# A ring of raw weight buffers with four units in place of eight, in a four-layer block in float32

### Which function is being tuned?

```python
def first_block(x, ...):
    for layer in range(DEPTH):                    # DEPTH = 2
        y = _mla_mixer(...) if layer % 2 == 0 else _mlstm_mixer(...)
        x = _layernorm(ALPHA * x + y, ln_w[layer], ln_b[layer])
    return x

def hgrn2_layer(x, norm_w, w_in, lb, out_norm_w, w_out):
    h = rmsnorm(x, norm_w)
    proj = h @ w_in                               # 2048 x 8192
    ...
    return x + (o.astype(x.dtype) @ w_out)        # 2048 x 2048

def shared_kv(x, norm_w, w_kvf, f_bias, k_norm_w):
    h = rmsnorm(x, norm_w)
    kvf = h @ w_kvf                               # 2048 x (2 * 2048 + 16)
    ...

def fox_layer(x, norm_w, w_in, q_norm_w, out_norm_w, w_out, k, v, F):
    h = rmsnorm(x, norm_w)
    proj = h @ w_in                               # 2048 x 4096
    ...
    return x + (o.astype(x.dtype) @ w_out)

def reference(x, positions, ...):
    x = first_block(x, ...)
    return second_block(x, ...)                   # hgrn2_layer, shared_kv, fox_layer
```

### Which lines change?

The ring `wraw` has four places instead of eight. The semaphores `w_loaded` are four, a load waits for the low part of the unit four before it, and 16 KB of each partition's on-chip memory are no longer used. Everything that is taken from `RAW` follows.

```diff
 COLS = 512
 KU = 2
-RAW = 8
+RAW = 4
 SPLIT = 4
```

### What did one profiled run look like?

One profiled execution on the slowest core, in us unless ns is written; L12 is line 12 of the kernel. 1 busy time (PEld: TensorE's weight loads), 2 busy tenths in 40 slices (PEclk: granted clock), 3 DMA queues, 4 the chain that ended last, 5 costly groups with the idle time before them and its releaser, 6 DMA issues.

```text
span 1823.9 us, 24555 instructions
## 1 busy us (share of the span) xinstructions
PE 1809.8 (99%) x8959; PEld 1526.8 (84%) x8959; DVE 1269.9 (70%) x1717; ACT 942.8 (52%) x1310; POOL 37.8 (2%) x116
## 2 busy tenths in 40 slices
PE   8999999999999999999999999999999999999999
PEld 7899998888888888887888888888878888888887
DVE  6676766588557755767887878787776556577764
ACT  4545554455465545636655545554445444565542
POOL 2000000000000004000000000000000000000000
PEclk9999999999999999999999999999999999999999
DMA  8555454668789887575554555544767776555453
GB/s 294 160 178 149 139 174 156 206 180 185 175 153 213 172 178 184 185 241 163 166 181 151 163 182 149 175 154 155 233 176 229 218 219 208 162 161 162 159 167 114
DMA packets 175068, 326.74 MB, mean 179 GB/s; under 512 B 16824, under 2 KB 24912, under 8 KB 174208
## 3 DMA queue, kind: packets, MB, share of 16 engines
q1 hardware_dynamic: 173840, 321.04, 61.3%
q10 hardware_dynamic: 576, 4.19, 0.6%
q0 software_dynamic: 560, 0.26, 0.1%
HBM read 319.68 MB, written 5.77 MB: 178 GB/s over the span
## 4 chain that ended last, share of the span: by engine, by line
PE 97%; DVE 1%; ACT 1%; issue 1%; DMA 0%; DVEq 0%
PE acc L366 28%; PE acc L368 27%; PE acc L367 27%; PE ps L615 2%; PE ps L2847 2%; PE ps L463 1%; PE acc L332 1%; PE acc L333 1%; PE acc L331 1%; PE ps L648 1%; DVE wlo L299 1%; ACT whi L284 1%; PE acc L349 0%; PE acc L350 0%; PE acc L353 0%
## 5 line engine op out<-in xcount | busy, mean ns | idle before, releaser
L299 DVE TENSOR_TENSOR wlo<-wraw,whi 128x1024 fp32r<-128x1024 f32 x579 | 699.1, 1223 | 335.3 <-ACT whi L284 332.5
L284 ACT ACTIVATE whi<-wraw 128x1024 fp32r<-128x1024 f32 x579 | 599.8, 1052 | 362.5 <-PE acc L368 330.2
L366 PE MATMUL acc<-whi,ta_hi 128*128 128x512 f32 x1664 | 659.7, 396 | 4.8 <-DVE wlo L299 2.7
L368 PE MATMUL acc<-whi,ta_lo 128*128 128x512 f32 x1664 | 649.2, 390 | 0.0
L367 PE MATMUL acc<-wlo,ta_hi 128*128 128x512 f32 x1664 | 647.8, 389 | 0.0
L366 PEld LDWEIGHTS acc<-whi,ta_hi 128*128 128x128 f32 x1664 | 312.6, 188 | 71.3 <-issue 4.1
L368 PEld LDWEIGHTS acc<-whi,ta_lo 128*128 128x128 f32 x1664 | 312.3, 188 | 66.7
L367 PEld LDWEIGHTS acc<-wlo,ta_hi 128*128 128x128 f32 x1664 | 312.8, 188 | 62.1
L366 PE MATMUL acc<-whi,tb_hi 128*128 128x512 f32 x576 | 228.2, 396 | 0.0
L368 PE MATMUL acc<-whi,tb_lo 128*128 128x512 f32 x576 | 224.8, 390 | 0.0
L367 PE MATMUL acc<-wlo,tb_hi 128*128 128x512 f32 x576 | 224.4, 390 | 0.0
(11 more groups left out here) (331 smaller groups left out, 1618.1 us busy)
## 6 DMA issues: line engine op xcount, KB each, us to landing
wraw<-in_ml_w_in SPq DMA_DIRECT2D x129, 512.0 KB, 5.9
wraw<-in_a_w_in SPq DMA_DIRECT2D x128, 512.0 KB, 3.8
wraw<-in_kv_w SPq DMA_DIRECT2D x64, 512.0 KB, 4.3
wraw<-in_b_w_in SPq DMA_DIRECT2D x64, 512.0 KB, 4.3
wraw<-in_mla_w_in SPq DMA_DIRECT2D x49, 512.0 KB, 4.6
wraw<-in_mla_w_out SPq DMA_DIRECT2D x32, 512.0 KB, 3.9
wraw<-in_ml_w_out SPq DMA_DIRECT2D x32, 512.0 KB, 4.6
wraw<-in_a_w_out SPq DMA_DIRECT2D x32, 512.0 KB, 4.0
```

Source lines behind the costliest of these rows:

```text
L284: nc.scalar.activation(unit_of(whi, n, SPLIT, w), unit_of(wraw, n, RAW, w), ACT.Copy).then_inc(w_high, 1)
L299: nc.vector.tensor_tensor(unit_of(wlo, n, SPLIT, w), unit_of(wraw, n, RAW, w), unit_of(whi, n, SPLIT, w).bitcast(F32), ALU.subtract).then_ ...
L366: nc.tensor.matmul(o, xh, wh, start=first, stop=False)
L368: m = nc.tensor.matmul(o, xl, wh, start=False, stop=end)
```

### How fast was the old version?

| | before |
|---|---|
| time, median of 3 runs | 1825.59 us (1825.57 to 1825.61) |
| span of the profiled execution | 1823.9 us |
| TensorE matmul busy | 1809.8 us (99%) |
| VectorE busy | 1269.9 us (70%) |
| ScalarE busy | 942.8 us (52%) |
| DMA moved | 326.74 MB, mean 179 GB/s |
| granted TensorE clock | 0.9 or more of full in every slice |

### What happened to the run time?

New time over old: 1.0148, so slower.

With four places the kernel takes 1851.87 us (1851.11 to 1855.73, 4 runs) against 1825.60 us before (4 runs): ratio 1.0148, 95% interval [1.0136, 1.0161], so 26.3 us slower.

The account below looks back on a forecast made before the run. The prediction took TensorE to bound the kernel and added 8 us in l2_out, 3 us in l1 and 1 us elsewhere: 1825.6 + 12 = 1837.6 us. It forecast 1837 us, between 1830 and 1849.

Parts of the forecast that it names:

- TensorE sets the end: Whole kernel: TensorE makes 97% of the chain that ended last and bounds the kernel; the change removes no work.
- the returns through DRAM: In l2_out, round trips through `squares` tied to load numbers come later; TensorE idles 3.4 and about 4.5 us, sum 8 us.
- chunk 0: In l2_out, its return follows load 28 and lands about 1313.7; VectorE waits 6.3 us, TensorE idles 3.4 us.
- chunk 1: In l2_out, its return follows load 30, wanted behind unit 27: 3.1 us more lateness, about 4.5 us idle.
- 1 us for everything outside the returns and the `l1` stretch: Elsewhere in the kernel: most loads land in 4 to 6 us and stay hidden although issued 10.9 us later; 1 us.
- the stretch of `l1`: From 520 to 600 us, `in_ml_w_in` loads land in 9.7 us against some 8 us available; 3 us lost.
- The sum: Whole kernel: 8 us in l2_out, 3 us in l1 and 1 us elsewhere, 12 us added to 1825.6 us.

### Why the prediction of 1837 us was wrong

- **The main cause.** Halving the ring issued every load four units later, and three transfers had less slack than that: the load of the 64-column gate weights (16.8 us from issue to landing, 16.6 before, and issued 17.7 us later), and two returns through DRAM that stand at fixed places in the same in-order queue. Putting the narrow load and the round trips back to their old moment with four places took 1828.6 us, against 1851.9 with the change and 1825.6 before; with eight places, holding back only the narrow load and the three loads of `l2_out` behind which those round trips stand (26, 28 and 30) took 1847.6. So 22 to 23 of the 26 us are the stalls of TensorE at these three transfers, with the half clock that followed them.
- **Right: TensorE sets the end, and no work is removed.** I said that TensorE bounds the kernel. VectorE and ScalarE are as busy as before, and idle time of TensorE is paid in full: each matmul's start after, less its start before, grows along the kernel and never falls by more than 0.1 us.
- **Right in kind, near in size: the returns through DRAM.** I forecast that VectorE would wait 6.3 us for chunk 0 and 3.1 us more for chunk 1, and TensorE 3.4 and 4.5 us, together 8 us. VectorE waited 8.1 and 4.7 us, TensorE 5.3 and 3.2 us. The returns were slower than the median I used: up to 5.9 and 6.3 us where I had 3.9, and the last return of chunk 0 had taken 5.9 us before the change too. The 8 us agree with the 8.5 us of idle TensorE by luck: one stall was put too short (3.4 us) and the other too long (4.5 us). A consumer that waits for the last of four transfers should be costed with the maximum of their landing times.
- **The step that failed: the sum had 1 us for everything outside the returns and the `l1` stretch.** I wrote that most loads land in 4 to 6 us and stay hidden, and that a load is issued 10.9 us later. The upper figure is a median over 129 loads of one matrix; the one that matters is the single narrow load, which lands in 16.6 us and was issued 17.7 us later. Its 16.6 us stood in the view of line 1039 before (11.3/12.9/16.6 us for the four loads from 359 us). The check that was missing is short: issue moves from 359.5 to the end of the low part four units ahead, 377.1 in the trace before; plus 16.6 is 393.7; ScalarE wanted it at 380.4. It gives 13.3 us of lateness (ScalarE waited 13.8), of which the split units in hand cover all but 8.0. With the clock behind it this one load cost 10.3 us.
- **The term that was missing: the clock.** Each stall was priced at its length. In or just behind each the granted clock went from 1.00 to 0.50, and some of the work behind it was done at that level, which cost 2.2, 2.5 and 1.7 us: 6.4 us on 16.5 us of stalls, nearly two fifths more. The Trainium skill, page "TensorE: Matmul & The Clock Gate", section "What's actually happening", says that the throttled state is the default and activity releases it; the 0.50 to 0.57 in the windows at the three stalls agree.
- **Right: the stretch of `l1`.** I put 3 us there, because loads that land in 9.7 us stand against some 8 us of slack. It cost 3.1 us in the trace of the change, 3.0 us when it was the only loss left, and 3.8 and 4.0 us in the traces with only the narrow load or only the round trips put back. ScalarE waited 33 times for the loads of `ml_w_in`, 41 us in all, and the split units hid most. The landing time itself was a little shorter with at most four loads under way: it went from 9.7 us (27 loads, 520 to 600 us) to 8.6 us (24 loads, 540 to 612 us); whether the one is the reason for the other was not tested.
- **The sum.** 8 + 3 + 1 = 12 us was forecast. Between the traces of before and after, 8.8 (returns, by the starts of the matmuls) + 3.1 (`l1`) + 8.1 (narrow load) + 6.4 (clock), with less than 0.2 elsewhere, make 26.6 us.

### What carries over to other kernels?

The depth of a prefetch ring is a time ahead, and here it was needed by the slowest transfer on it, not by the median one: for every kind of load list the longest time to landing beside the time between its new issue and its use. Anything else that is placed by load number in the same in-order queue moves with the depth; when the ring is made shallower, move it to the number that keeps its old moment. Price a stall of TensorE of several microseconds with what the clock takes behind it as well, here 1.7 to 2.5 us for stalls of 3.2 to 8.0 us.

### What did the hardware show?

- A load of 512 KB in 2048 pieces of 256 bytes took 16.6 us before and 16.8 us after; those just ahead of it, of the same size in pieces of 2 KB, took 3.8 to 4.4 us, and the three issued behind it on the same queue took 14.8 to 15.9 us. The rate while it ran, in the view of DMA from 377 to 395 us (40 slices of 0.45 us), stays near 50 GB/s for its first 5 us:

```profile
GB/s 0 0 12 65 40 42 60 53 59 47 43 53 100 85 99 89 86 82 75 93 73 83 112 147 134 150 170 195 212 224 201 146 144 146 150 150 156 149 127 127
DMA packets 2766, 1.88 MB, mean 105 GB/s; under 512 B 2103, under 2 KB 2103, under 8 KB 2766
```

  The Trainium skill, page "DMA: Bandwidth & Descriptors", section "Why small descriptors are slow (HBM only)", gives two fixed costs of each small piece, about 3 cycles on a bus inside the DMA engine (11 cycles where 256 bytes need 8) and 32 bytes of descriptor data. An estimate from these figures of the page, 11/8 times 288/256, is 1.5 times the time. The load took about four times as long as its neighbours, so the trace agrees in direction and not in size; what makes up the rest is open, and no run here varied the size of the pieces.
- The granted clock did not fall at every stall. With eight places and the four loads held back, TensorE waited 1.5 us behind the return of chunk 1 and the clock stayed at 1.00; it fell at the stalls of 3.2, 5.3 and 8.0 us in the trace of the change.
- The loss behind the return of chunk 1 differed between kernels that have the same order there: it was 5.1 us in the trace of the change, 7.8 us with the narrow load issued sooner, and 2.7 us with eight places and the same four loads held back. The last of the four transfers of that return took 6.3, 8.1 and 4.7 us from issue to landing in these traces, and VectorE waited 4.7, 6.5 and 3.2 us for it, so the cost follows that landing. What made the same transfer slower or faster is open. The change's own runs spread from 1851.1 to 1855.7 us, against 0.2 us before; it fits that landing times enter the total once transfers lie on the path.
